# One single column block per first feed-forward layer in place of three, with 14 pairs of blocks in place of 13

**Profiler page.** The page is one execution under the profiler, slowest core; times in us unless marked ns, Lnnn a source line. Parts: engine busy times, 40 slices in busy tenths (PEclk is TensorE's granted clock), DMA queues, the critical chain, the costliest instruction groups (busy, mean ns, idle before and its releaser), DMA issues.

```text
span 2534.6 us, 38409 instructions
## 1 busy us (share of the span) xinstructions
PE 2483.6 (98%) x15181; PEld 2161.7 (85%) x15181; DVE 1700.4 (67%) x3249; ACT 1296.5 (51%) x2558; POOL 406.0 (16%) x476
## 2 busy tenths in 40 slices
PE   7999999999999999999999999999999999999998
PEld 6876777899988978888897999889898887999888
DVE  5476977688853499887774988535735744988533
ACT  4365544367732445554654687424534453677422
POOL 2233342200000155543010100000000100100000
PEclk9999999999999999999999999999999999999999
DMA  9532234434443233213431343332321441333332
GB/s 284 135 93 71 71 95 125 131 97 121 118 132 92 77 106 94 59 59 92 126 87 49 89 117 109 92 99 82 92 76 34 132 127 51 91 109 109 92 97 87
DMA packets 455093, 253.29 MB, mean 100 GB/s; under 512 B 16459, under 2 KB 449311, under 8 KB 454912
## 3 DMA queue, kind: packets, MB, share of 16 engines
q1 hardware_dynamic: 451615, 243.18, 33.5%
q0 software_dynamic: 3152, 7.59, 1.2%
q10 hardware_dynamic: 144, 0.07, 0.0%
HBM read 247.99 MB, written 2.80 MB: 99 GB/s over the span
## 4 chain that ended last, share of the span: by engine, by line
PE 84%; DVE 9%; ACT 3%; issue 2%; DMA 1%; SPq 1%; POOL 0%; DVEq 0%; ACTq 0%; POOLq 0%
PE ps L1133 15%; PE ps L1141 14%; PE ps L1135 14%; PE ps L1198 4%; PE ps L1200 4%; PE ps L1203 4%; PE ps L1048 4%; PE ps L1050 4%; PE ps L1046 4%; PE ps L1374 1%; PE ps L1717 1%; PE ps L1739 1%; PE ps L1389 1%; PE ps L1064 1%; PE ps L1066 1%
## 5 line engine op out<-in xcount | busy, mean ns | idle before, releaser
L1947 ACT ACTIVATE wh<-w_f 128x512 fp32r<-128x512 f32 (+2 forms) x621 | 351.7, 615 | 336.4 <-PE ps L1141 157.2
L2911 DVE TENSOR_TENSOR w_r<-w_f,wh 128x512 fp32r<-128x512 f32 (+1 forms) x459 | 296.0, 688 | 336.0 <-ACT wh L1947 335.4
L1133 PE MATMUL ps<-XH,wh 128*128 128x512 f32 (+1 forms) x1136 | 457.9, 403 | 5.2 <-ACT wh L1947 4.2
L1135 PE MATMUL ps<-XL,wh 128*128 128x512 f32 (+2 forms) x1016 | 397.9, 392 | 0.2 <-DVE XL L3431 0.2
L1141 PE MATMUL ps<-XH,w_r 128*128 128x512 f32 (+2 forms) x1160 | 310.5, 391 | 0.9 <-DVE w_r L2911 0.6
L1135 PE MATMUL ps<-arena_r,wh 128*128 128x512 f32 (+1 forms) x808 | 296.4, 373 | 0.1
L4210 POOL TENSOR_TENSOR w_r<-w_f,wh 128x256 fp32r<-128x256 f32 (+1 forms) x314 | 237.1, 786 | 353.3 <-ACT wh L1947 353.3
L1133 PEld LDWEIGHTS ps<-XH,wh 128*128 128x128 f32 (+1 forms) x1136 | 211.8, 186 | 68.3 <-issue 14.9
L1141 PEld LDWEIGHTS ps<-XH,w_r 128*128 128x128 f32 (+2 forms) x1160 | 216.2, 186 | 51.4 <-DVE w_r L2911 3.2
L1135 PEld LDWEIGHTS ps<-XL,wh 128*128 128x128 f32 (+2 forms) x1016 | 189.3, 186 | 43.1 <-issue 1.9
L1133 PE MATMUL ps<-arena_r,wh 128*128 128x512 f32 (+1 forms) x568 | 210.3, 378 | 2.1 <-ACT wh L1947 2.1
(11 more groups left out here) (505 smaller groups left out, 5969.1 us busy)
## 6 DMA issues: line engine op xcount, KB each, us to landing
w_f<-in_mlp_w SPq DMA_DIRECT2D x126, 512.0 KB, 4.0
w_f<-in_w_ff SPq DMA_DIRECT2D x63, 512.0 KB, 4.1
w_f<-in_w_in SPq DMA_DIRECT2D x49, 512.0 KB, 3.8
w_f<-in_ada_w SPq DMA_DIRECT2D x35, 512.0 KB, 4.0
w_f<-in_even_w_in SPq DMA_DIRECT2D x35, 512.0 KB, 3.8
w_f<-in_odd_w_in SPq DMA_DIRECT2D x23, 512.0 KB, 3.7
w_f<-in_even_w_out SPq DMA_DIRECT2D x16, 512.0 KB, 4.0
w_f<-in_xa_w_v SPq DMA_DIRECT2D x16, 512.0 KB, 3.5
```

The lines of the kernel that those rows point to most:

```text
L1133: e.matmul(b, hi[:, k, :], xh, start=u.first and k == 0, stop=False)
L1135: e.matmul(b, hi[:, k, :], xl, start=False, stop=False)
L1947: e.activation(high_flat(u)[:, s], flat(u, 0)[:, s], ACT.Copy).then_inc(act.sem, act.up("high", u.n, i))
L2911: e.tensor_tensor(low[:, s], raw_[:, s], high[:, s], ALU.subtract).then_inc(dve.sem, dve.up("low", u.n, i))
```

**Timings so far.**

| what | before |
|---|---|
| median time, 3 runs | 2534.08 us |
| the profiled execution's own time | 2536.29 us |
| span in the profile | 2534.6 us |
| TensorE (PE) busy | 2483.6 us, 98% of the span |
| VectorE (DVE) busy | 1700.4 us, 67% |
| ScalarE (ACT) busy | 1296.5 us, 51% |
| GpSimd (POOL) busy | 406.0 us, 16% |
| PE's share of the chain that ended last | 84% (DVE 9%, ACT 3%) |
| DMA, mean over the span | 100 GB/s |

**Reference program.**

```python
D_MODEL = 1024
SEQ = 512
D_FF = 4 * D_MODEL
D_FF_2 = 4 * D_MODEL
...
        # first_block
        u2 = rmsnorm(x, norm_mlp[l]) * (1.0 + scale2) + shift2
        h = jnp.square(jax.nn.relu(u2 @ w_ff1[l]))
        x = x + gate2 * (h @ w_ff2[l])
...
def sq_relu_mlp(x, w1, w2):
    return jnp.square(jax.nn.relu(x @ w1)) @ w2
...
        # second_block, for i in range(DEPTH_2), DEPTH_2 = 2
        h = layer_norm(DEEPNORM_ALPHA * h + sq_relu_mlp(h, mlp_w1[i], mlp_w2[i]),
                       ln_g[i, 2], ln_b[i, 2])
```

**Change tried.** The single blocks after the lead become one in place of three, so 28 blocks form 14 pairs. The one single gets a slot of its own for its high part (in place of a lead block's slot), and that area is one of the four product slots; the other three are the slots of the second layer's first three blocks. The first pair's products are worked in the order 1, 2, 5, 6, 3, 7, so that two products on plain input come first. The splits of the input sums, until now made together ahead of the last singles, stand one by one between the first products in both engines' lists, and the results of the lead blocks and of the single are worked after them. The added weight columns of the first network's modulation (`ADA_AFTER`) move by one pair.

```diff
--- before.py
+++ after.py
@@ -79,16 +79,17 @@
 
 ADA_LATE = 40
 
-SINGLES = 3
+SINGLES = 1
 QUARTER = KC // 2
 PRODUCTS = (1, 5, 2, 6, 3, 7)
+FIRST_PRODUCTS = (1, 2, 5, 6, 3, 7)
 LAST_PRODUCTS = (1, 5, 6, 3, 7, 2, 4)
 PRODUCT_SLOTS = 4
 O_SUMS = 16512
 O_PRODUCT = O_SUMS + 8 * S * 2 + HALF_SHIFT
 NEAR = 8
 
-ADA_AFTER = {1: 0, 4: 1, 7: 2, 10: 3}
+ADA_AFTER = {2: 0, 5: 1, 8: 2, 11: 3}
 ADA_SECOND = ADA_LATE + len(ADA_AFTER)
 
 
@@ -287,7 +288,7 @@
 
     n, order = sum(u.paired is not None for u in us) // 2, []
     for j in range(n - 1):
-        order += [(j, PRODUCTS[0])] + ([(j - 1, 4)] if j else []) + [(j, p) for p in PRODUCTS[1:]]
+        order += [(j, PRODUCTS[0])] + ([(j - 1, 4)] if j else []) + [(j, p) for p in (PRODUCTS if j else FIRST_PRODUCTS)[1:]]
     return order + [(n - 1, 1), (n - 2, 4)] + [(n - 1, p) for p in LAST_PRODUCTS[1:]]
 
 
@@ -357,7 +358,7 @@
     def mlp(stage, w1, w2, x):
         first = after_norm((stage, "ff1"), columns_of(("ff1", stage), w1, 0, FF, x))
         plans[stage, "ff1"], plans[stage, "pairs"] = first[:SINGLES], first[SINGLES:]
-        plans[stage, "ff1"][-1].high = HIGH_SLOTS
+        plans[stage, "ff1"][-1].high = HIGH_SLOTS + LEAD
         for u in plans[stage, "pairs"]:
             u.split, u.paired = False, stage
         if stage == 0:
@@ -475,7 +476,7 @@
         if u.split:
             u.high_before, high_users[u.high] = high_users.get(u.high), u
     for stage in range(3):
-        for n, u in zip((0, 1, 2), plans[stage, "ff2"][0:1] + [u for u in plans[stage, "ff2"][1:] if u.name != "ada"][:2]):
+        for n, u in zip((0, 2, 3), plans[stage, "ff2"][0:1] + [u for u in plans[stage, "ff2"][1:] if u.name != "ada"][:2]):
             u.high_after = "product", stage, len(products_of(plans[stage, "pairs"])) - PRODUCT_SLOTS + n
     by_name = {(u.name, u.m): u for u in every}
     for u in every[by_name["cv", 0].n:by_name["gate", KC].n] + every[by_name["evv", 1].n:by_name["yout", KC - 1].n + 1]:
@@ -733,12 +734,16 @@
 
         def product_slot(st, i):
 
-            u, v, w_ = plans[st, "ff1"][0], plans[st, "ff1"][1], plans[st, "ff2"][0]
-            a = {0: high_slots[u.high], 1: high_slots[v.high], 3: high_slots[w_.high]}.get(i % PRODUCT_SLOTS)
-            a = last_slot if a is None else a[:, HALF_SHIFT:HALF_SHIFT + 2 * QUARTER * WC]
+            u = slot_heirs[st][i % PRODUCT_SLOTS]
+            a = high_slots[u.high]
+            a = a if u.high == HIGH_SLOTS + LEAD else a[:, HALF_SHIFT:HALF_SHIFT + 2 * QUARTER * WC]
             return a.rearrange("p (two k c) -> p two k c", two=2, k=QUARTER)
 
-        last_slot = area(O_PRODUCT, 2 * QUARTER * WC, r=True)[0]
+        high_slots.append(area(O_PRODUCT, 2 * QUARTER * WC, r=True)[0])
+        slot_heirs = []
+        for st in range(3):
+            single, (a, b, c) = plans[st, "ff1"][0], [u for u in units if u.high_after and u.high_after[1] == st]
+            slot_heirs.append((b, c, a, single))
 
         def ada_sums(st):
             return {product_orders[st].index((j + 1, 2)): ada_late[n] for j, n in ADA_AFTER.items()} if st == 0 else {}
@@ -752,9 +757,9 @@
 
             if i >= PRODUCT_SLOTS:
                 return pe, "product", st, i - PRODUCT_SLOTS
-            if i < 2:
-                return pe, "unit", plans[st, "ff1"][i].n
-            return pe, "unit", plans[(st, "ff1"), "lead"][0].n
+            if i == PRODUCT_SLOTS - 1:
+                return pe, "unit", plans[st, "ff1"][0].n
+            return pe, "unit", slot_heirs[st][i].high_before.n
 
         def pair_of(st, j):
             return [u for u in plans[st, "pairs"] if u.paired is not None][2 * j:2 * j + 2]
@@ -2166,21 +2171,21 @@
                     act.sem, act.up("xbc tanh", m))
                 lin.free(act, "xbc", m)
 
-            def sums_high(st, source, bias=None):
-
-
-                for n, p in enumerate((5, 6, 7, 4)):
-                    t, high = sums[n][:, 1, :, :], sums_r[n][:, 0, :, :]
-                    w.wait_ge(dve, "sum", st, p)
-                    if p in NO_BIAS:
-                        e.activation(high, t, ACT.Copy).then_inc(act.sem, act.up("sum high", st, p))
-                    else:
-                        for k in range(QUARTER):
-                            c = bias(k + QUARTER) if p == BIAS else bias_step[:, k:k + 1]
-                            e.activation(high[:, k, :], t[:, k, :], ACT.Identity, bias=c, scale=1.0).then_inc(
-                                act.sem, act.up("sum high", st, p))
-
-            def block_products(st, single, late):
+            def sum_high(st, p, bias):
+
+
+                n = (5, 6, 7, 4).index(p)
+                t, high = sums[n][:, 1, :, :], sums_r[n][:, 0, :, :]
+                w.wait_ge(dve, "sum", st, p)
+                if p in NO_BIAS:
+                    e.activation(high, t, ACT.Copy).then_inc(act.sem, act.up("sum high", st, p))
+                else:
+                    for k in range(QUARTER):
+                        c = bias(k + QUARTER) if p == BIAS else bias_step[:, k:k + 1]
+                        e.activation(high[:, k, :], t[:, k, :], ACT.Identity, bias=c, scale=1.0).then_inc(
+                            act.sem, act.up("sum high", st, p))
+
+            def block_products(st, early, late):
 
 
                 order, squared = product_orders[st], []
@@ -2223,8 +2228,7 @@
                         squared.append((u.m, act.count))
 
                 for i in range(len(order) + PRODUCT_SLOTS):
-                    if i == PRODUCT_SLOTS:
-                        run_steps([single])
+                    early(i)
                     done = order[i - PRODUCT_SLOTS] if i >= PRODUCT_SLOTS else None
                     if done:
                         w.wait_ge(pe, "product", st, i - PRODUCT_SLOTS)
@@ -2444,10 +2448,6 @@
             half_norm("r0", plans["w_o", "tail"], plans[(0, "ff1"), "lead"], modulated_high)
 
             def mlp(st, column, bias=None):
-                run(((st, "ff1"), "lead"))
-                run_steps(plans[st, "ff1"][:1])
-                sums_high(st, None, column)
-                run_steps(plans[st, "ff1"][1:-1])
                 todo, order, biases = list(range(FC)), product_orders[st], list(range(KC))
 
                 def rest(n=2):
@@ -2456,6 +2456,18 @@
                             m = todo.pop(0)
                             w.wait_ge(pe, "product", st, order.index((len(order) // 7 - 1, 1)) if m < NEAR else len(order) - 1)
                             ffn_part(st, m)
+
+                def early(i):
+                    if i == 0:
+                        sum_high(st, 5, column)
+                    elif i == 2:
+                        run(((st, "ff1"), "lead"))
+                        sum_high(st, 6, column)
+                    elif i == 3:
+                        sum_high(st, 7, column)
+                        sum_high(st, 4, column)
+                    elif i == PRODUCT_SLOTS:
+                        run((st, "ff1"))
 
                 def late(i):
                     if bias and biases and i % 6 == 0 and i < -8:
@@ -2465,7 +2477,7 @@
                     if i in (1, 3):
                         round_to(plans[st, "ff2"][i // 2].n)
 
-                block_products(st, plans[st, "ff1"][-1], late)
+                block_products(st, early, late)
                 rest()
                 for u in plans[st, "ff2"]:
                     run_steps([u])
@@ -3489,22 +3501,22 @@
                 w.wait_ge(dve, "sum", st, 6)
                 e.tensor_tensor(t[4], b21, t[6], ALU.subtract).then_inc(dve.sem, dve.up("sum", st, 4))
 
-            def sums_low(st, bias):
-
-                for n, p in enumerate((5, 6, 7, 4)):
-                    t, low, high = sums[n][:, 1, :, :], sums_r[n][:, 1, :, :], sums_r[n][:, 0, :, :].bitcast(F32)
-                    w.wait_ge(act, "sum high", st, p)
-                    if p == 6:
-                        w.wait_ge(dve, "sum", st, 4)
-                    if p in NO_BIAS:
-                        e.tensor_tensor(low, t, high, ALU.subtract).then_inc(dve.sem, dve.up("sum low", st, p))
-                    else:
-                        for k in range(QUARTER):
-                            c = bias(k + QUARTER) if p == BIAS else bias_step[:, k:k + 1]
-                            e.scalar_tensor_tensor(out=low[:, k, :], in0=t[:, k, :], scalar=c, in1=high[:, k, :],
-                                                   op0=ALU.add, op1=ALU.subtract).then_inc(dve.sem, dve.up("sum low", st, p))
-
-            def block_products(st, late):
+            def sum_low(st, p, bias):
+
+                n = (5, 6, 7, 4).index(p)
+                t, low, high = sums[n][:, 1, :, :], sums_r[n][:, 1, :, :], sums_r[n][:, 0, :, :].bitcast(F32)
+                w.wait_ge(act, "sum high", st, p)
+                if p == 6:
+                    w.wait_ge(dve, "sum", st, 4)
+                if p in NO_BIAS:
```

(22 more changed lines are left out.)

**Effect.** Change in run time: +0.78%.

The changed kernel takes 2551.16 us (median of 6 runs, 2550.38 to 2558.72) against 2533.78 us for the kernel before (6 runs, 2528.41 to 2538.67). The ratio is 1.0078, 95% interval 1.0065 to 1.0091: 17.4 us slower, where 2532 was forecast.

The account below looks back on a forecast made before the run. TensorE was taken to bound the kernel where the change acts. A gain of 3.5 us less 3 at the layers' starts left about 1 us, 3 with stalls at their low end; 2 was taken: 2532 us, range 2526 to 2538.

Parts of the forecast that it names:

- The gain: Per layer, two single blocks (10.90 us) replaced by one pair (9.52 to 10.0 us): 0.9 to 1.4 us, 3 to 4 in three.
- The size of the waits at the start: At the pairs' earlier start, VectorE falls 1 to 2 us behind: 0 to 2 us lost per layer, 1 likely, 3 in all.
- a list of VectorE's work: After input sums end at 545.73: two splits of about 1.7 us, two of 1.2, 0.65 per weight sum and low part.
- One network was taken for three: The first network's block times and VectorE's list at its start gave per-layer figures, used for all three layers.
- The forecast's own counter-case: Each layer's start: ScalarE and VectorE exchange input sums' splits late, PE stalls 6 us or more; 2548 us; slower chance 0.05.

**Why the prediction was wrong.**

**The gain was right.** The forecast took 10.9 us for two single blocks and 9.5 us for a pair of seven products, a gain of up to 1.4 us per network. In the trace of the changed kernel the stretch from the start of the leads' last matmul to the first product fell from 16.7 to 5.8 us, 10.9 us, and later products are still 1.36 us apart: 3 x 1.4 = 4.1 us were there to be had. That rests on these distances; no kernel with one single block ran faster than the kernel before.

**The size of the waits at the start was the step that failed.** The forecast gave 0 to 2 us per network, from a list of VectorE's work compared with the time at which the products' low parts are ready; measured were 4.4, 6.8 and 6.6 us of waiting. The list had VectorE 1 to 2 us behind around the eighth product, and there the long wait came. But the eighth product of a layer, the first pair's last (product 4), adds to sums that VectorE must first have read and added up (product 7's result), and in VectorE's list that addition stands two products further on than the low part of the eighth. TensorE waited 4.4 us for it in each network. The forecast looked at what the products read, and missed what must be read out before a product may write. That was not all of it: with the addition of that result alone moved ahead, the kernel took 2545.3 us, and 7 of the 17 us came back. The forecast also had 0.65 us for each weight sum and low part, and two operations of its list took 0.7 to 0.9 us longer (last section).

**The main cause**: the two singles that went took 10.9 us of TensorE's time but only 4 to 6 us of VectorE's, and VectorE's list was already nearly or wholly the limit. So VectorE is late at the start of the pairs, by 4.4 us in the first network. The times, in us, count from the start of the leads' last matmul (543.27 and 547.25 us in the first network, 1439.19 and 1442.99 in the second) to the end of that result's addition (VectorE), and to the eighth product at TensorE's own pace:

| | VectorE ready, before | changed | TensorE there, before | changed |
|---|---|---|---|---|
| network 1 | 26.2 | 20.2 | 26.7 | 15.8 |
| network 2 | 27.2 | 23.5 | 26.7 | 15.8 |

The differences in the changed kernel, 4.4 and 7.7 us, are about the waits that the trace shows (4.4, and 6.8 in four pieces). With three singles put back, and the input sums' splits made together in the time that TensorE spends on the singles, as before the change, the kernel took 2532.7 us, the ratio to the kernel before 0.9998; the new order of the first products and the new weight slots were kept in it. With three singles put back but the splits left between the first products, it took 2547.0 us, ratio 1.0059, as VectorE stood idle 6.1 us for the second single: the room that the singles give must be used for the splits. With one single, but VectorE's splits of the input sums all but left out, the first network's wait fell from 4.4 to 0.6 us and the ratio from 1.0078 to 1.0021. With the four splits together at the head of the pairs, the waits only moved, from the eighth product to the first, and the ratio was 1.0062.

**One network was taken for three.** The estimate rested on the first network's rows. In the second and third VectorE comes out of the layer norm some 3.2 us later against TensorE, and even the kernel before waited 0.42 and 0.25 us there. With the splits of both VectorE and ScalarE all but left out, 3.3 us of waiting remained in each of these two, and the time was 1.0042 of the kernel before.

**The lower clock was left out.** After each wait of 4.4 us the granted clock fell to the lower of its two levels, 1.2 GHz (0.50 from 565.5 to 572.3 us in the first network), and two products took 5.1, 4.5 and 4.4 us in place of 2.8: 5.6 us in all. When product 7's result was added earlier, the waits came in pieces of about 1 us and the clock stayed at 1.00.

**The sum**: 17.8 us of waits (4.4, 6.8 and 6.6) less 0.7 that were there before, plus 5.6 of slow clock, less the gain of 4.1, makes 18.6 us; 17.4 were measured. That they come so near is in part chance: the sum leaves out the change of pace told in the last section, by which the third network of the traced kernel before lost more than 4 us.

**The forecast's own counter-case came near in size, by another path.** It named ScalarE and VectorE handing the input sums' splits to each other too late, 6 us or more per network, and 2548 us, but gave slower by over 0.5% a chance of 0.05. The waits are of that size, 17.8 us, but the match is partly luck: waits for the hand-over of the splits (1.0 us for ScalarE's copy, 0.6 for VectorE's split) come only in the second and third network, and the bulk was the late addition behind VectorE's load. VectorE adds the result at 567.1 us from sums ready at 561.6, behind everything that stands ahead of it in its list. The Trainium skill, "TensorE: Matmul & The Clock Gate", section "Architectural detail: the array is 16× 32×32, not 1× 128×128", says that ScalarE and VectorE work off their queues strictly in order ("ACT/DVE are strict FIFO"); the trace agrees, with these 5.5 us.

**What stays open**: with product 7's result added earlier and VectorE's squares of the leads' results moved four products later as well, the ratio was 1.0066, no better than without the second move (1.0051), and no trace tells why. How much the longer operations beside GpSimd (last section) add to the waits is not shown either.

**What to carry to other kernels.**

Before work is taken off the busiest engine, draw up the second engine's list from the last point where it was free to the last thing that a wait needs, and count both directions: operands to be made ready, and results to be read out before the accumulator may be used again. Work that is slow for its worth on the bound engine may be the time in which another engine catches up; here 10.9 us of plain matmuls covered VectorE's splits.

**What was not expected of the hardware.**

- The clock's price depends on how waiting is cut up: one wait of 4.4 us was followed by two products at up to twice their time, three waits of 1.1, 1.0 and 0.7 us by none. With VectorE's splits all but left out, the second network had waits of 0.9 and 2.8 us; with ScalarE's left out as well it had one of 3.3 us, and the two products behind it took 5.3 us in place of 2.8.
- Some of VectorE's operations took longer beside GpSimd's. In the changed kernel the weight sum at 549.58 us took 1.53 us, where others of its shape take 0.68, and GpSimd squared a lead's result from 548.51 to 550.57; the low part at 557.01 took 1.35 in place of 0.68, with GpSimd at work from 555.41 to 557.81. In the second network a split took 2.06 us in place of 1.22 and a low part 1.36, again beside GpSimd's two squares. That is 1.5 us of VectorE's list ahead of the wait in each of the two. No run moved these squares, so what they cost in time is not shown.
- TensorE showed two paces at a granted clock of 1.00. In the kernel before, groups of the chain in the first network are first 1.41 us apart and from 590 us on 1.36:

```profile
586.63 0.47 PE ps L1203 x4
588.04 0.47 PE ps L1203 x4
```

The layer's stretch in the third network of the kernel before ran nearly throughout at the slower pace (146.0 us), that of the changed kernel at the faster (149.2), as did the kernel with three singles and the splits made in their time (142.0). So the traces of the kernels before and after differ by 15.7 us in the three layers, although the changed kernel's stretches are 19.6 us longer than those of that kernel with three singles. What sets the pace stays open.
